# Two mixture-of-experts layers on one core: the last early expert weights wait for the first gathered tokens

**Profiler page.** The page is one execution under the profiler, slowest core; times in us unless marked ns, Lnnn a source line. Parts: engine busy times, 40 slices in busy tenths (PEclk is TensorE's granted clock), DMA queues, the critical chain, the costliest instruction groups (busy, mean ns, idle before and its releaser), DMA issues.

```text
span 1820.2 us, 22897 instructions
## 1 busy us (share of the span) xinstructions
PE 1622.4 (89%) x9041; PEld 886.8 (49%) x9041; DVE 539.6 (30%) x1227; ACT 331.4 (18%) x709; POOL 392.5 (22%) x377
## 2 busy tenths in 40 slices
PE   7998999899998998777878759999999998899885
PEld 4445666354545554343433335544444445567653
DVE  3765554752324221010010022614400015221110
ACT  3002453112322000000000030313410003111110
POOL 0121442876201111111111110014201000223322
PEclk9999999999997999999999979999999999899998
DMA  8343111243656999999999975921051265799995
GB/s 305 102 127 116 47 47 59 86 184 132 214 228 255 358 413 416 418 419 418 416 420 419 413 230 144 271 97 46 1 91 64 76 260 223 283 403 392 398 402 212
DMA packets 103479, 437.15 MB, mean 240 GB/s; under 512 B 16249, under 2 KB 23961, under 8 KB 77137
## 3 DMA queue, kind: packets, MB, share of 16 engines
q1 hardware_dynamic: 75888, 387.12, 55.0%
q0 software_dynamic: 18320, 30.76, 6.1%
q10 hardware_dynamic: 9168, 17.84, 2.6%
HBM read 410.98 MB, written 40.65 MB: 248 GB/s over the span
## 4 chain that ended last, share of the span: by engine, by line
PE 58%; DMA 25%; DVE 6%; POOL 5%; issue 2%; ACT 2%; SPq 1%; ACTq 0%; DVEq 0%; POOLq 0%
PE ps L278 23%; DMA ring<-in_w 18%; PE ps L1904 9%; PE ps L1443 6%; PE ps L1920 4%; DMA ring<-in_w_expert_up 3%; PE ps L2417 2%; PE ps L756 2%; DMA kept<-in_w_expert_gate 1%; PE ps L811 1%; PE ps L844 1%; PE ps L2920 1%; PE ps L761 1%; PE ps L859 1%; PE ps L1895 1%
## 5 line engine op out<-in xcount | busy, mean ns | idle before, releaser
L1904 PE MATMUL ps<-ring,work 128*64 128x256 f32 (+1 forms) x2784 | 252.3, 330 | 36.1 <-DMA ring<-in_w 29.4
L278 PE MATMUL ps<-kept,ring 128*128 128x512 f32 x592 | 256.1, 593 | 4.3 <-ACT kept L542 1.3
L1904 PEld LDWEIGHTS ps<-ring,work 128*64 128x64 f32 x2784 | 173.0, 137 | 120.9 <-DMA ring<-in_w 47.9
L278 PEld LDWEIGHTS ps<-kept,ring 128*128 128x128 f32 x592 | 111.8, 190 | 145.9 <-issue 142.0
L2032 DVE TENSOR_TENSOR work<-work,ps 128x256 f32<-128x256 f32 (+1 forms) x64 | 22.7, 355 | 500.6 <-PE ps L1904 500.6
L1920 PE MATMUL ps<-ring,work 128*64 128x512 f32 x536 | 128.9, 617 | 32.9 <-DMA ring<-in_w 24.9
L2071 POOL DMA_INDIRECT hres<-work,rowdst x33 | 51.7, 1567 | 411.4 <-ACT work L1998 397.0
L1904 PE MATMUL ps<-kept,work 128*64 128x256 f32 (+1 forms) x1280 | 118.4, 335 | 20.9 <-DMA kept<-in_w 13.8
L278 PE MATMUL ps<-ring,kept 128*128 128x512 f32 (+1 forms) x320 | 125.1, 550 | 0.7 <-PE ps L278 0.7
L1904 PEld LDWEIGHTS ps<-kept,work 128*64 128x64 f32 x1280 | 82.0, 140 | 60.5 <-DMA kept<-in_w 22.1
L1988 ACT ACTIVATE work<-ps 128x256 f32<-128x256 f32 (+1 forms) x64 | 21.2, 331 | 448.5 <-PE ps L1904 448.5
(11 more groups left out here) (470 smaller groups left out, 2000.5 us busy)
## 6 DMA issues: line engine op xcount, KB each, us to landing
ring<-in_w SPq DMA_DIRECT2D x65, 2048.0 KB, 42.1
kept<-in_w SPq DMA_DIRECT2D x28, 2048.0 KB, 42.3
ring<-in_w_in SPq DMA_DIRECT2D x13, 2048.0 KB, 14.3
ring<-in_w_expert_down SPq DMA_DIRECT2D x23, 1024.0 KB, 19.4
ring<-in_w_expert_gate SPq DMA_DIRECT2D x22, 1024.0 KB, 17.8
ring<-in_w_expert_up SPq DMA_DIRECT2D x22, 1024.0 KB, 18.9
kept<-in_w_expert_gate SPq DMA_DIRECT2D x10, 1024.0 KB, 21.7
kept<-in_w_expert_down SPq DMA_DIRECT2D x10, 1024.0 KB, 22.4
```

Of the source, the lines that this page charges most:

```text
L278: last = nc.tensor.matmul(out_, l, r, start=i == 0, stop=i == len(pairs) - 1)
L1904: last = nc.tensor.matmul(dst[64 * hf:64 * hf + 64, :], xT[:, k, :], view[:, k * ff + hf * hw:k * ff + hf * hw + hw], start=k == 0, stop=k ...
```

**Timings so far.**

| quantity | value |
|---|---|
| median of 3 runs | 1823.74 us (1819.11 to 1825.46) |
| the profiled execution's own time | 1822.1 us |
| its span | 1820.2 us |
| TensorE busy / weight loads | 1622.4 us (89%) / 886.8 us (49%) |
| VectorE / ScalarE / GpSimd busy | 539.6 / 331.4 / 392.5 us |
| HBM | 410.98 MB read, 40.65 MB written, 248 GB/s over the span |
| chain that ended last | TensorE 58%, DMA 25%, VectorE 6%, GpSimd 5% |
| mean granted clock of TensorE | 0.969 of full speed |

**Computes.**

```python
def second_block(x, ...):
    ...
    x = x + mixed @ w_out[l]
    x = x + _hier_moe(_rmsnorm(x, norm_ffn_g[l]), ...)

def _hier_moe(x, w_rg, b_rg, w_re, b_re, w_gate, w_up, w_down):
    g_prob = jax.nn.softmax((xt @ w_rg).astype(f32) + b_rg.astype(f32), axis=-1)
    g_top, g_sel = lax.top_k(g_prob, 1)
    e_logits = ((xt @ w_re).astype(f32) + b_re.astype(f32)).reshape(t, N_EXPERT_GROUPS, EXPERTS_PER_GROUP)
    ...
    e_top, e_idx = lax.top_k(e_prob, TOP_K)
    w = g_top * e_top / jnp.sum(e_top, axis=-1, keepdims=True)
    ...
    for e in range(N_EXPERTS_2):
        h = jax.nn.silu(xt @ w_gate[e]) * (xt @ w_up[e])
        y = y + combine[:, e:e + 1] * (h @ w_down[e])
```

**Patch.** Three edits. ScalarE issues the store of the fourth residual tile (`x[:, 3, :]`) before it waits for VectorE's `gshift`, and no longer after the two exponentials. TensorE runs three instead of five unread products ahead of the first pair. SP waits for the landing of the first gathered pair (`xg{m}_0`) before loads 9 and the second half of 8 in the first mixture, and before 16, 18, 19 and 17 in the second (in the second, the wait for all logits now also stands ahead of load 16).

```diff
                 keep_logits(3)
+                act.dma_start(acc(m)[3 * P:SEQ, :], x[:, 3, :]).then_inc(S(f"xinit{m}"), 16)
                 act.wait_ge(S(f"gshift{m}"), since(f"gshift{m}") + 1)
                 nc.scalar.activation(tg[:, :, 4:8], tg[:, :, 4:8], ACT.Exp).then_inc(S(f"gexp{m}"), 1)
                 nc.scalar.activation(tg[:, :, 24:25], tg[:, :, 24:25], ACT.Exp).then_inc(S(f"gexp{m}"), 1)
-                act.dma_start(acc(m)[3 * P:SEQ, :], x[:, 3, :]).then_inc(S(f"xinit{m}"), 16)
...
-            keep_busy(0, 5)
+            keep_busy(0, 3)
             turn(0)
...
+            def first_gathered():
+                sp.wait_ge(S(f"xg{m}_0"), since(f"xg{m}_0") + 16)
+
...
                 load(7, 1)
                 turned_used()
+                first_gathered()
                 load(9)
                 x_sent(4)
                 load(8, 1)
...
                 rows_sent(4)
+                turned_used()
+                first_gathered()
                 load(16)
-                turned_used()
                 load(18)
                 load(19)
                 x_sent(4)
```

**Predicted.** The prediction took both loops to be bound later by the weight transfers, so the stream's start counts. Gather and clock savings were summed as 5.5 + 5.5 = 11 us, giving 1813 us, range 1804 to 1821.

**Outcome.** Run time went down by 0.7%.

The changed kernel took 1810.44 us (median of 6 runs, 1805.77 to 1817.3) against 1822.95 us for the kernel before (6 runs, 1819.11 to 1825.46): a ratio of 0.993, 95% interval 0.9914 to 0.9945, so 12.5 us less. The forecast was 1813 us.

The account below looks back on a forecast made before the run.

Parts of the forecast that it names:

- an earlier first gather: Entry of both expert loops: first gather meets emptied queues, 4.5 to 5 us; some 3.5 and 4.5 us less.
- a spared fall of TensorE's clock: Behind TensorE's wait at both loop entries: shorter idle time spares part of the fall to half clock, about 2 us each.
- The rival: Loop entries: gather time is own latency; fewer filler products mean half clock longer, some 3 us each, 1830 us; slower 0.03.
- the 5.5 us each of the forecast: Both weight streams start earlier by the gather and clock savings, stay full, so 5.5 us per mixture reaches the end.
- holding the loads back costs nothing: Loop entries: 3 MB and 4 MB of held loads, 7 and 10 us at about 0.41 MB per us, fit the gaps.
- the gap behind the gather: DMA engines nearly idle between early loads and stream: 0.20 busy at 585 to 590 us, 0.01 at 1560 to 1570 us.
- dropping two of the five unread products matters: TensorE filler before the tokens: five products end at 579.2 us, three near 577.4 us, ahead of the earlier tokens.
- The early store of the fourth residual tile: Ahead of the first gather: the store leaves the gather's way; included in the sum, no size of its own.
- 3 MB and 4 MB: Loads moved from before the first gather's landing to after it, in the first and second mixture.

**Why the prediction was right.**

**The mechanism.** The forecast was 11 us less in equal parts from the two mixtures, by an earlier first gather (the fetch of the tokens of the first two experts) and a spared fall of TensorE's clock; measured were 12.5 us less, of which 6.1 and 5.4 us in the two expert loops. (A loop is counted from the issue of its first gather to its last accumulation, or to the end of the span.) The main cause of the outcome is that the last early weight loads no longer stand in the DMA queues ahead of the first gather. With the wait of SyncE (SP) for the first gather alone added to the kernel before, both loops became as short as in the changed kernel (478.1 and 267.8 us, against 484.4 and 273.4 us), and the launch took 1813.83 us against 1822.81 us. With that wait taken out of the changed kernel, both went back (484.5 and 274.0 us) and the time was 1.0008 of the kernel before. With the wait in the first mixture only, only the first loop was short (478.2 and 274.0 us).

**The gather was contention, not latency.** The rival held that 8 us is the gather's own time. Without the weights it took 3.81 and 4.12 us; estimated were 4.5 to 5 us. The saving was 4.4 and 5.1 us, where 3.5 and 4.5 us had been put down. The traces show what kind of contention it was. In the kernel before not one byte of the first mixture's gathers moved in the first 4 us after the first one's issue, while the loads moved 1.25 MB; with one more 1 MB load issued ahead of it (early store and three unread products, no wait) it was the same, while the loads moved 1.71 MB. In the changed kernel, with the queues drained, the gathers moved 0.44 MB in those 4 us. The first bytes moved 1.8 to 2.0 us after the issue there and 4.8 to 5.0 us after it in the kernel before. So about 3 of the 4.4 us are a longer wait before the gather's first byte. The Trainium skill ("DMA: Bandwidth & Descriptors", section "Queues, rings and completion order") says that each DMA engine takes turns between the queues that hold work, one packet at a time. The traces agree with that only from the fifth microsecond on, when loads and gathers moved side by side (0.88 and 0.76 MB in 4 us in the kernel without the wait); for the first 4 us they show no such turns. What held the gather back in that time wasn't isolated.

**The clock.** The forecast gave it about 2 us a loop. From the moment when TensorE began to transpose the first tokens to the first load that waits for an eaten weight unit it took 13.5 and 13.1 us before and 10.6 and 10.5 us after, 2.9 and 2.5 us less; in the first mixture this is the first 32 products, 6.61 us at clock 0.50 and 3.67 us at 1.00. With 8 and 9 unread products (a filler whose result nobody reads) in place of 5 in the kernel before, which keep TensorE busy while the gather stays slow, the loops fell by 3.3 and 1.7 us: the clock's share exists without the shorter gather. By the whole launch it is less sure: 1820.32 us against 1822.69 us, ratio 0.9988 with an interval from 0.9976 to 1.0. What TensorE did before the clock fell: in the kernel before it was at 1.00 when the unread products ended, stayed there through 2.92 us of idle time and the 1.09 us in which it transposed the tokens, and fell to 0.50 during the next 1.41 us of idle time, ahead of the experts. With 4.58 us of idle time it fell before the tokens. With 0.40 or 0.55 us ahead of the tokens, and the same 1.41 us behind them, it stayed at 1.00. The Trainium skill ("TensorE: Matmul & The Clock Gate", Part 1) names the same two states, 1.2 and 2.4 GHz, and these rows agree with it.

**What reached the end.** Gather and clock together let SP issue the first load of the loop 7.4 and 7.6 us earlier, more than the 5.5 us each of the forecast. Only 6.1 and 5.4 us reached the loops' ends. The forecast said that holding the loads back costs nothing, as they fit into the gap behind the gather. That step was wrong: before, the last of them had landed at 587.3 us, 8.4 us ahead of the loop's first own load; in the changed kernel that load is issued at 589.25 us and the last held one lands only at 592.1 us, so the stream queues behind it. In the second mixture the last held load lands at 1559.8 us and the stream begins at 1554.57 us. The two errors, savings put down too small and this loss left out, nearly cancelled, so the nearness of 1813 us to the measured 1810.44 us is in part luck. The forecast's addition had a slip too: its terms are 3.5 + 2 us and 4.5 + 2 us, which make 12 us and not 5.5 + 5.5 = 11 us. Holding the loads until the first gate unit had been eaten, 6.2 and 4.7 us longer, with TensorE's entry unchanged, lengthened the loops by a further 0.9 and 1.3 us. This suggests that the bytes moved around the entry count, and not TensorE's entry alone; the launch times of the two kernels (ratios 0.9955 and 0.993) are too close to show it.

**The filler and the store.** The forecast said that dropping two of the five unread products matters, because five would end after the earlier tokens. They do: with the wait alone, five products and the late store, the gather landed 4.0 and 4.6 us after its issue and the tokens were transposed from 4.2 and 5.5 us on, 0.4 and 1.3 us later than in the changed kernel. But the loops were no longer (478.1 and 267.8 us against 478.3 and 268.0 us). The early store of the fourth residual tile was in the sum too. Beside the wait it can be worth no more to the gather than those 0.2 and 0.5 us (4.0 and 4.6 us against 3.8 and 4.1 us), and nothing of it reached the loops' ends. That step failed: the two edits together are worth nothing that these runs can measure, with the wait or without it. Neither was run alone. Without the wait the early store even lets the last 1 MB load go ahead of the gather, which stayed at 8.10 and 8.53 us.

**A size that was off.** The forecast moved 3 MB and 4 MB from ahead of the gather to behind it. The trace of the kernel before shows that the last 1 MB load of each group had waited for the store of the fourth residual tile anyway: it was issued at 581.96 us in the first mixture and 1555.75 us in the second, 0.2 and 0.3 us before TensorE began to transpose the tokens. What the wait took out of the gather's way was 2 MB and 3 MB.

**What stays open.** The bytes moved in the 50 us around the entry, at the 416 GB/s of the loop, account for most loop lengths: against the kernel before, the changed one moved 2.8 and 2.4 MB more, which are 6.9 and 5.6 us, and its loops got 6.1 and 5.4 us shorter; with 8 and 9 unread products it was 3.2 and 1.6 us by bytes and 3.3 and 1.7 us by the loops. With the loads held longer it doesn't fit: 1.0 and 1.1 MB less than in the changed kernel are 2.4 and 2.6 us, and the loops lost 0.9 and 1.3 us. What gives back the last 1 to 1.5 us wasn't isolated.

**What to carry to other kernels.**

Prefetches that aren't needed for a while shouldn't be queued just ahead of a small transfer that everything waits for, if the engines stand idle right behind it: here this took 4.4 and 5.1 us off the transfer, and the idle time of the DMA engines moved ahead of it and became shorter. Look for a DMA share near 1.0 during a short gather and near 0 right after it. Count the gain by the bytes that have been moved once the loop's own stream runs, and not only by how much earlier its first load is issued: 7.4 and 7.6 us earlier gave 6.1 and 5.4 us.

**What the runs showed of the hardware.**

- An indirect gather of one pair landed 3.75 to 4.6 us after its issue with the load queues drained, and 8.02 to 9.47 us after it with 3 to 4 MB of loads issued in the 7 us ahead of it.
- With those loads queued, none of the gather's bytes moved in the first 4 us after its issue, in any of the seven first gathers so placed (1.1 to 1.7 MB of loads did); with the queues drained 0.44 and 0.51 MB of the gathers moved in that time.
- The same 32 products (128x256, fp32) took 3.67 us at full clock and 6.61 us with the clock at half for nearly all of them. An idle time of 2.92 us ahead of the tokens and one of 1.41 us behind them brought that; 0.40 us ahead and the same 1.41 us behind did not.
- Profiled executions of almost the same code reached the first expert loop at 573.9 to 580.2 us. A difference of 5 us between two single spans says nothing about a loop until both are counted from the same event.
